# First adaptive matrix in two column halves, with the projection begun on the first four blocks

**Profile.** The page is one execution under the profiler, slowest core; times in us unless marked ns, Lnnn a source line. Parts: engine busy times, 40 slices in busy tenths (PEclk is TensorE's granted clock), DMA queues, the critical chain, the costliest instruction groups (busy, mean ns, idle before and its releaser), DMA issues.

```text
span 1426.1 us, 18340 instructions
## 1 busy us (share of the span) xinstructions
PE 1401.2 (98%) x6886; PEld 1136.4 (80%) x6886; DVE 1228.5 (86%) x1077; ACT 901.0 (63%) x800; POOL 51.2 (4%) x91
## 2 busy tenths in 40 slices
PE   5999999999999999999999999999999999999999
PEld 2774899996775888888888888888888888888886
DVE  3679777776887899999999899999899989999987
ACT  3173534342274677777777777777777777777774
POOL 0010000000000000000000000000000000000012
PEclk9999999999999999999999999999999999999999
DMA  9976669779618899999999999999999999999995
GB/s 367 400 318 215 246 226 361 266 271 379 242 57 326 308 370 352 377 393 391 346 397 396 340 396 393 367 370 393 393 342 397 395 341 396 393 372 364 394 391 148
DMA packets 195824, 484.50 MB, mean 340 GB/s; under 512 B 8926, under 2 KB 31684, under 8 KB 191684
## 3 DMA queue, kind: packets, MB, share of 16 engines
q1 hardware_dynamic: 187056, 451.17, 84.5%
q0 software_dynamic: 6480, 32.52, 6.1%
q10 hardware_dynamic: 2244, 0.22, 0.1%
HBM read 473.40 MB, written 10.49 MB: 339 GB/s over the span
## 4 chain that ended last, share of the span: by engine, by line
PE 93%; DVE 3%; DMA 2%; ACT 1%; issue 1%; SPq 0%; DVEq 0%; ACTq 0%
PE ps L1077 21%; PE ps L1079 21%; PE ps L1078 21%; PE ps L889 4%; PE ps L734 4%; PE ps L927 3%; PE ps L926 3%; PE ps L928 2%; DMA arena<-in_w_ada 2%; PE ps L1120 2%; PE ps L727 2%; PE ps L934 1%; PE ps L936 1%; PE ps L935 1%; PE ps L783 1%; PE ps L689 1%
## 5 line engine op out<-in xcount | busy, mean ns | idle before, releaser
L2003 DVE TENSOR_TENSOR split_r<-arena,split_r 128x2048 fp32r<-128x2048 f32 x336 | 763.4, 2288 | 62.2 <-ACT split_r L1408 61.6
L1408 ACT ACTIVATE split_r<-arena 128x2048 fp32r<-128x2048 f32 x334 | 640.2, 1917 | 125.4 <-PE ps L1079 122.1
L1077 PE MATMUL ps<-split_r,tokens_r 128*128 128x512 f32 x1280 | 505.4, 395 | 0.0
L1079 PE MATMUL ps<-split_r,tokens_r 128*128 128x512 f32 x1280 | 499.3, 390 | 0.0
L1078 PE MATMUL ps<-split_r,tokens_r 128*128 128x512 f32 x1280 | 498.3, 389 | 0.0
L1079 PEld LDWEIGHTS ps<-split_r,tokens_r 128*128 128x128 f32 x1280 | 240.2, 188 | 51.2
L1078 PEld LDWEIGHTS ps<-split_r,tokens_r 128*128 128x128 f32 x1280 | 240.6, 188 | 48.0
L1077 PEld LDWEIGHTS ps<-split_r,tokens_r 128*128 128x128 f32 x1280 | 240.4, 188 | 48.0 <-DVE split_r L2003 0.4
L926 PE MATMUL ps<-tokens_r,split_r 128*128 128x256 f32 x352 | 99.2, 282 | 0.2 <-DVE split_r L1843 0.2
L927 PE MATMUL ps<-hT_r,split_r 128*128 128x256 f32 x352 | 99.2, 282 | 0.0
L928 PE MATMUL ps<-tokens_r,split_r 128*128 128x256 f32 x352 | 98.5, 280 | 0.0
(11 more groups left out here) (361 smaller groups left out, 1320.5 us busy)
## 6 DMA issues: line engine op xcount, KB each, us to landing
arena<-in_moe_w_gate SPq DMA_DIRECT2D x57, 2048.0 KB, 10.6
arena<-in_moe_w_up SPq DMA_DIRECT2D x57, 2048.0 KB, 10.9
arena<-in_moe_w_down SPq DMA_DIRECT2D x56, 2048.0 KB, 10.3
arena<-in_w_ada POOLq DMA_DIRECT2D x10, 1536.0 KB, 10.1
arena<-in_w_ada SPq DMA_DIRECT2D x14, 1024.0 KB, 17.3
arena<-in_ffn_w_gate SPq DMA_DIRECT2D x11, 1024.0 KB, 6.6
arena<-in_ffn_w_up SPq DMA_DIRECT2D x11, 1024.0 KB, 13.1
arena<-in_ffn_w_down SPq DMA_DIRECT2D x11, 1024.0 KB, 14.7
```

Source lines behind the costliest of these rows:

```text
L1077: mm(out_, xh, h, start=first, stop=False, skip_group_check=True)
L1079: return mm(out_, xl, h, start=False, stop=last_, skip_group_check=True)
L1408: A(wh[:, j % SPLITS, :], piece_half(j), ACT.Copy).then_inc(sem("w_hi"), 1)
L2003: v.tensor_tensor(wl[:, j % SPLITS, :], piece_half(j), wh[:, j % SPLITS, :].bitcast(F32), ALU.subtract).then_inc(sem("w_lo"), 1)
```

**Old kernel.**

| | before |
|---|---|
| median of 3 runs | 1427.05 us (1426.17 to 1427.18) |
| profiled execution, its own time | 1427.69 us |
| its span | 1426.1 us |
| PE busy | 1401.2 us (98%) |
| DVE busy | 1228.5 us (86%) |
| ACT busy | 901.0 us (63%) |
| bytes moved by DMA | 484.50 MB, mean 340 GB/s |
| TensorE clock granted, mean | 0.999 |

**Reference program.**

```python
c_act = jax.nn.silu(c)
for l in range(DEPTH):
    shift, scale, gate = split(c_act @ w_ada[l, 0] + b_ada[l, 0], 3)
    h = _rms(x, norm_gain[l, 0]) * (1.0 + scale) + shift
    x = x + gate * _hybrid_mixer(h, ...)          # h @ w_in[l] first; attention and RG-LRU; @ w_out[l]
    shift, scale, gate = split(c_act @ w_ada[l, 1] + b_ada[l, 1], 3)
    h = _rms(x, norm_gain[l, 1]) * (1.0 + scale) + shift
    x = x + gate * (_swiglu(h, ...) if l == 0 else _moe(h, ...))   # top 2 of 8 experts
```

**Modification.** The 2,048 columns of the first matrix are loaded as two halves; each half holds the shift and scale columns of four blocks, in transfers of eight 128-row pieces with rows of two times 2 KB. The first half stands ahead of the first two pairs of w_in, the second half behind them. The first half is summed, turned and applied to blocks 0 to 3; the norm of blocks 4 to 7 is copied to `hT` unmodulated. The projection takes blocks 0 and 1, then TensorE sums the second half, goes on with blocks 2 and 3, and turns the sums to columns in between; VectorE modulates blocks 4 to 7 in place. The set-up tables of VectorE (`setup_tables`) move behind the first modulation. Of the second matrix's steps, k = 2 moves between the two attention outputs and k = 3 to the first tile's update, in front of k = 6; the transfers for k = 4, 5, 6 move to the end of the list's first part. The first subtraction for the dense channel mixer moves behind the updates of x.

```diff
-        fills = [("ada", 0, k, c, []) for k, c in enumerate(SS0)]
+        fills = [("first", 0, i, c, []) for i, c in enumerate(FIRST[0])]
         fills += [("win", 0, 0, SPLIT0, []), ("win", 0, 1, SPLIT0 + 1, [])]
-        fills += [("gate", 0, i, None, []) for i in range(7)]
+        fills += [("first", 1, i, c, []) for i, c in enumerate(FIRST[1])]
+        fills += [("gate", 0, i, None, {0: [("ada_row", 3), ("ada_red", 1)]}.get(i, [])) for i in range(4)]
         fills += [("win", 0, 2, SPLIT0 + 2, [])]
-        fills += [("ada", 1, 0, TOKENS, [("ada_row", 4)]), ("ada", 1, 1, 0, [])]
+        fills += [("gate", 0, i, None, {4: [("ada_row", 6)]}.get(i, [])) for i in range(4, 7)]
         fills += [("win", 0, 3, SPLIT0 + 3, [])]
-        fills += [("ada", 1, 2, 1, []), ("ada", 1, 3, 2, [])]
+        fills += [("ada", 1, 0, TOKENS, []), ("ada", 1, 1, 0, [])]
         fills += [("bias", 0, 0, None, [])]
         fills += [("small", 0, 0, None, [("wbd_zero", 1)])]
-        fills += [("ada", 1, 4 + c, c, [("ada_step", STEP0 + 1 + c)]) for c in range(3)]
+        fills += [("ada", 1, 2, 1, []), ("ada", 1, 3, 2, [])]
         fills += [("wout", 0, i, SPLIT0 + (0, 1, 3)[i], [("rec_ps", 2)] if i == 0 else []) for i in range(3)]
         fills += [("ada", 1, 7, SPLIT0 + 2, [])]
+        fills += [("ada", 1, 4 + c, c, [("ada_step", STEP0 + 1 + c)]) for c in range(3)]
...
+            def first_rows(h, i, bank):
+
+                w = part(place(wait_fill(pe, "first", h, i), CELL), 0, 3, 2, D // 2)
+                for j, k in enumerate(FIRST_KS[i]):
+                    for r in range(2):
+                        g0 = 32 * (2 * (k % 2) + r)
+                        last = mm(ps[g0:g0 + 32, bank, :], cpad[:, k, 31 - r:63 - r], w[:, j, r, :],
+                                  start=k < 2, stop=k >= KD - 2, skip_group_check=True)
                 last.then_inc(sem("ada_row"), 1)
...
+                    if l == 0 and i == 1:
+                        pe.wait_ge(sem("hT_act"), 3)
+                        for c in range(3):
+                            first_rows(1, c, 2)
+                    if l == 0:
+                        for k in pair:
+                            if k < 2:
+                                pe.wait_ge(sem("hT_act"), k + 1)
+                            else:
+                                pe.wait_ge(sem("hT_dve"), (1, 2, 4, 5, 6, 7)[k - 2])
...
                     for k in pair:
                         last = recurrent(0, k)
+                    if l == 0 and i == 1:
+                        pe.wait_ge(sem("row_sb"), 2)
+                        pe.wait_ge(sem("hT_dve"), 3)
+                        row_columns(rowbuf, 3).then_inc(sem("ada_red"), 1)
...
-                modulation(0)
+                first_modulation(0)
                 dve.wait_ge(sem("xT_ps"), 1)
-                dve.wait_ge(sem("mod"), 1)
-                for j in range(KD // 2, KD):
-                    last = v.tensor_scalar(hT[:, j, :], ps[:, j // 2, (j % 2) * SEQ:(j % 2 + 1) * SEQ],
-                                           adaA[:, 0, j:j + 1], adav[:, 0, j:j + 1], ALU.mult, ALU.add)
-                last.then_inc(sem("hT_dve"), 1)
+                for j in (2, 3):
+                    v.tensor_scalar(hT[:, j, :], ps[:, 1, (j - 2) * SEQ:(j - 1) * SEQ], adaA[:, 0, j:j + 1],
+                                    adav[:, 0, j:j + 1], ALU.mult, ALU.add).then_inc(sem("hT_dve"), 1)
+                v.tensor_copy(hT[:, 6:8, :].rearrange("p k n -> p (k n)"), ps[:, 3, :]).then_inc(sem("hT_dve"), 1)
+                setup_tables()
...
                 rope_tables(l)
                 if l == 0:
+                    first_modulation(1)
+                    dve.wait_ge(sem("hT_act"), 3)
+                    dve.wait_ge(sem("hT_dve"), 3)
+                    for j in range(4, KD):
+                        v.tensor_scalar(hT[:, j, :], hT[:, j, :], adaA[:, 0, j:j + 1], adav[:, 0, j:j + 1], ALU.mult,
+                                        ALU.add).then_inc(sem("hT_dve"), 1)
                     dve.wait_ge(sem("a_set"), 6)
                     v.tensor_copy(lone, cpad[:, ON_PE[0]:ON_PE[0] + 2, 31:63]).then_inc(sem("cpad"), 1)
                     steps("gate", 0, range(KD))
-                    steps("ada", 1, range(4))
+                    steps("ada", 1, range(2))
                     gate_broadcast(0, 2)
...
                 link(v.tensor_scalar(lr, lr, 0.5, 0.5, ALU.mult, ALU.add))
+                if l == 0:
+                    steps("ada", 1, (2,))
                 heads_out(1)
...
                     for half in range(2):
                         update(t, half, 0, rs[:, t:t + 1])
                     if l == 0:
-                        steps("ada", 1, (6 + t,))
+                        steps("ada", 1, (3, 6) if t == 0 else (7,))
...
                 update(0, 0, 1, rs[:, 4:5])
                 if l == 1:
                     low(0, 0)
-                else:
-                    dve.wait_ge(sem("f_hi"), 1)
-                    v.tensor_tensor(wl[:, 0, :], unit("g", 0), wh[:, 0, :].bitcast(F32), ALU.subtract)\
-                        .then_inc(sem("f_lo"), 1)
                 update(0, 1, 1, rs[:, 4:5])
                 update(1, 0, 1, rs[:, 5:6])
                 normalise(2 * l + 1, 0)
...
                 if l == 1:
                     evacuate_tile(3, 0)
                 else:
+                    dve.wait_ge(sem("f_hi"), 1)
+                    v.tensor_tensor(wl[:, 0, :], unit("g", 0), wh[:, 0, :].bitcast(F32), ALU.subtract)\
+                        .then_inc(sem("f_lo"), 1)
                     modulation(1)
                 normalise(2 * l + 1, 1)
```

More of the change, by code:

```diff
@@ L259, in trunk @@
         units.append(("d", CHUNKS - 1))
-        SS0 = (0, 1, 2, TOKENS, 5, 6, 7, 8)
+        FIRST = ((0, 1, 2), (6, 7, 8))
+        FIRST_KS = ((0, 1, 2), (3, 4, 5), (6, 7))
         STEP0 = KD + 1
-        fills = [("ada", 0, k, c, []) for k, c in enumerate(SS0)]
+        fills = [("first", 0, i, c, []) for i, c in enumerate(FIRST[0])]
         fills += [("win", 0, 0, SPLIT0, []), ("win", 0, 1, SPLIT0 + 1, [])]
-        fills += [("gate", 0, i, None, []) for i in range(7)]
+        fills += [("first", 1, i, c, []) for i, c in enumerate(FIRST[1])]
+        fills += [("gate", 0, i, None, {0: [("ada_row", 3), ("ada_red", 1)]}.get(i, [])) for i in range(4)]
         fills += [("win", 0, 2, SPLIT0 + 2, [])]
-        fills += [("ada", 1, 0, TOKENS, [("ada_row", 4)]), ("ada", 1, 1, 0, [])]
+        fills += [("gate", 0, i, None, {4: [("ada_row", 6)]}.get(i, [])) for i in range(4, 7)]
         fills += [("win", 0, 3, SPLIT0 + 3, [])]
-        fills += [("ada", 1, 2, 1, []), ("ada", 1, 3, 2, [])]
+        fills += [("ada", 1, 0, TOKENS, []), ("ada", 1, 1, 0, [])]
         fills += [("bias", 0, 0, None, [])]
         fills += [("small", 0, 0, None, [("wbd_zero", 1)])]
-        fills += [("ada", 1, 4 + c, c, [("ada_step", STEP0 + 1 + c)]) for c in range(3)]
+        fills += [("ada", 1, 2, 1, []), ("ada", 1, 3, 2, [])]
         fills += [("wout", 0, i, SPLIT0 + (0, 1, 3)[i], [("rec_ps", 2)] if i == 0 else []) for i in range(3)]
         fills += [("ada", 1, 7, SPLIT0 + 2, [])]
+        fills += [("ada", 1, 4 + c, c, [("ada_step", STEP0 + 1 + c)]) for c in range(3)]
         GATE = (((0, 1, 1, 2 * D), (1, 1, 2, 2 * D), (2, 1, TOKENS, 2 * D), (3, 1, 5, 2 * D), (4, 1, 6, 2 * D),
@@ L326, in trunk @@
             fills.append(("moe", 0, i, None, {0: [("rec_ps", 4)], 2: [("rec", 2)], 3: [("rg_ps", 4)], 5: [("wout_done", 13)]}.get(i, [])))
-        n_dma = {"ada": 1, "win": 1, "wout": 1, "small": 6}
+        n_dma = {"first": 1, "ada": 1, "win": 1, "wout": 1, "small": 6}
         landed, total = {}, {}
@@ L330, in trunk @@
             if kind in n_dma:
-                total[cell] = total.get(cell, 0) + 16 * n_dma[kind]
+                total[cell] = total.get(cell, 0) + 16 * (len(FIRST_KS[i]) if kind == "first" else n_dma[kind])
                 landed[kind, a, i] = (cell, total[cell])
@@ L436, in _ @@
         def _(sp):
-            sp.dma_start(x[:, :, :], x_in[0].rearrange("(t p) d -> p t d", p=P)).then_inc(sem("x_in"), 16)
+            sp.dma_start(x[:, :, :], x_in[0].rearrange("(t p) d -> p t d", p=P)).then_inc(sem("x_gate_in"), 16)
             def piece(i, e):
@@ L465, in _ @@
                 s = fill_sem(cell)
-                if kind == "ada":
+                if kind == "first":
+                    k0, n = FIRST_KS[i][0], len(FIRST_KS[i])
+                    src = w_ada[0, 0, k0 * P:(k0 + n) * P, 0:2 * D].rearrange("(k p) (s h n) -> p k s h n", p=P, s=2, h=2)
+                    dst = part(place(cell, CELL), 0, n, 2, D // 2)
+                    for j in range(n):
+                        sp.dma_start(dst[:, j, :, :], src[:, j, :, a, :]).then_inc(s, 16)
+                elif kind == "ada":
                     w = ada_cols(a)
@@ L470, in _ @@
                     dst, src = gate_piece(a, i)
-                    sp.dma_start(dst, src).then_inc(sem("gate_in"), 16)
```

(123 more changed lines are left out.)

**Forecast.** The prediction took transfers to bound the first 34 us, then TensorE's products, with VectorE's in-order work giving much back. Its terms, -7.9 + 0.6 + 5.1 = -2.2 us, led to 1425.2 us, range 1420.0 to 1429.0.

**Effect.** About level: a run takes 0.24% more time than it did.

| | before | after |
|---|---|---|
| median (13 runs each) | 1427.01 us (1425.61 to 1427.73) | 1429.88 us (1429.23 to 1431.52) |
| ratio to before, 95% interval | | 1.0024 (1.0016 to 1.0031) |
| span of the profiled execution | 1426.1 us | 1428.9 us |
| PE busy | 1401.2 us | 1401.9 us |
| DVE busy | 1228.5 us | 1229.7 us |

What follows compares the result with a forecast made beforehand.

Steps and rivals of the forecast that it cites:

- Blocks 4 to 7 start 7.9 us earlier.: Projection at the front: with the second half there at about 35.5 us, blocks 4 to 7 start near 46.3 us.
- The mark it started from: Projection at the front: blocks 4 to 7 start at 54.15 us before the change, after transfers that set the first 34 us.
- Step 2 between the attention outputs costs 0.6 us.: Attention: VectorE has 1.79 us of idle time there for the 2.35 us of step k = 2, about +0.6 us.
- The wait for k = 6 is about 5 us.: Behind the first output tile: the transfer, issued only when step 3 ends, takes an estimated 5 us while VectorE waits.
- The extra step and the moved subtraction cancel.: VectorE behind the first output tile: the extra step (+2.35 us) and the subtraction behind the updates (-2.29 us) cancel.
- The wait costs 5.1 us, through the next norm.: Behind the first output tile: VectorE's wait is not covered and delays the next norm, which TensorE needs, +5.1 us.
- Longer pauses may cost some tenths in clock.: TensorE: its longer pauses may cost some tenths of a us in clock, outside the sum.
- Later stages only shift along: Later stages of the kernel: they only shift in time with what comes before, with no further gain or loss.
- a 3 us gain with a 7 us wait: Strongest slower case: late second half and clock drops shrink the front's gain to 3 us, the wait grows to 7, 1431 us.

**Why the prediction was wrong.**

A step, below, is VectorE's multiply-add with one row block k of the second adaptive matrix. The main cause of the slowdown is one transfer, the rows for k = 6, that could be issued only after VectorE's step 3. Step 6, the next instruction on VectorE, needed it and waited 5.56 us. TensorE then stood 3.67 us before the last bank of the output projection, and its next eight products took 6.26 us in place of 3.46 us. With nothing changed but the cells of k = 5 and k = 6 exchanged, the wait, the pause and the slow products were gone, and the kernel took 1424.17 us, against 1426.7 us for the kernel before, measured beside it, and 1429.88 us with the change as it was made. The same late steps put into the kernel before, without the new front, cost it about 6 us (1433.04 us).

The forecast added up to -2.2 us; at the channel mixer +2.98 us were measured. Of the 5.2 us between them, 3.7 lie in the gain at the front, which was forecast too large, and 1.5 in the wait with what followed it, which was forecast too small. Point by point, with the steps of the forecast:

- **"Blocks 4 to 7 start 7.9 us earlier."** This step failed most. They started 4.16 us earlier (49.99 us against 54.15), so the term was mis-sized by 3.7 us, in two parts. The second half was forecast for 35.5 us by the mean rate of the kernel before and arrived at 38.1 us: 2.6 us. From there TensorE took 11.9 us, where the sum had 9.7 of products and about 1 of column sums: two pieces of such work were left, the sums of the half's last rows (1.06 us) and the turning of the sums into columns (0.8 us), and the products took 0.3 us more; together 1.1 us more than forecast.
- **The mark it started from.** The forecast took 54.15 us as the time that the transfers set. In that execution TensorE's clock had fallen to 0.50 from 31.2 to 33.6 us; in the kernel before with only the late steps moved, whose matrix landed at the same time, it was 1.00, and blocks 4 to 7 started at 53.32 us. Against that the new front won 3.3 us.
- **Why the half came late.** Loading the same matrix in 2 KB rows, and so in sixteen transfers in place of eight, delayed it by 1.1 us in the kernel before (29.50 against 28.39 us; 379 against 414 GB/s from 3 to 12 us). The Trainium skill, page "DMA: Bandwidth & Descriptors", Specifications, gives 512 B as the least transfer for full rate. Both row sizes lie above that, and the run was slower all the same; whether by its rows or by its number of transfers is not shown. The other 1.5 us are not settled: the changed kernel moved only 205 and 197 GB/s in two slices near 13 us, a dip that the 2 KB rows alone did not show (356 and 286), but that both other runs with the new front had. What caused it was not tried.
- **"Step 2 between the attention outputs costs 0.6 us."** Right: the gain fell from 4.16 to 3.57 us there.
- **"The wait for k = 6 is about 5 us."** Right: 5.56 us.
- **"The extra step and the moved subtraction cancel."** Right, as the run with the exchanged cells shows: from the row sums to the first product of the channel mixer TensorE needed 26.81 us, as before the change.
- **"The wait costs 5.1 us, through the next norm."** The kind was right, the size was 6.5 us, and a part of the way was missing. VectorE carried the wait to the norm and the modulation, as forecast: from the start of step 3 to the modulation it took 26.76 us (120.06 to 146.82), against 20.27 (120.14 to 140.41) with the cells exchanged. Of these 6.5 us, 5.56 are the wait and 0.86 a second wait, for TensorE. TensorE had met another wait, which the forecast did not have: the last output bank holds row sums that VectorE reads after step 7, so TensorE stopped in the middle of the projection. 3.67 us of pause and 2.80 us of slow products make 6.47 us, and so TensorE came last, by the 0.86 us that VectorE waited.
- **"Longer pauses may cost some tenths in clock."** They cost TensorE 2.8 us. The granted clock was 1.00 until the pause, 0.78 in it and 0.59 in the 6.26 us behind it; single products rose from 592 ns to at most 1,219 ns. The Trainium skill, page "TensorE: Matmul & The Clock Gate", Part 1, says that TensorE has two levels, 1.2 and 2.4 GHz, and drops to the lower one when idle. The trace agrees: 1,219 is 2.06 times 592. The kernel lost less than TensorE, by an estimate from these rows about 0.9 us: at full clock VectorE, late by its own wait, would have held the modulation for all but those 0.86 us. No run parts the two.
- **"Later stages only shift along."** Right: +2.98 us at the start of the channel mixer, +2.8 us at the end of the span.

The corrected sum is -4.16 + 0.59 + 6.55 = +2.98 us at the channel mixer. The forecast had weighed a 3 us gain with a 7 us wait only as its far side, and so its range ended too low.

**What to carry to other kernels.**

- When a step moves later on an in-order engine, follow also what its end frees: a load into the freed buffer can be issued only then, and a consumer right behind the step waits for the whole transfer (5.56 us for 1 MiB here). Give the freed buffer to the consumer that runs last; that exchange of two cells took the kernel from 1429.88 to 1424.17 us.
- Look for every wait of the bottleneck engine on the delayed one, also in the code, not only for the one that the chain of waits names in the kernel before: a wait that has slack there shows no row. Then price the pause with the slow products behind it, and count of that only what goes beyond the other engine's own delay (about 0.9 us of 2.8 here, by an estimate).
- An early start at the front is worth what the next in-order engine lets through: with VectorE's steps left in place it was worth nothing (1427.49 us against 1426.7).

**What the runs showed of the hardware that was not expected.**

- A pause of 3.67 us in a stage with TensorE otherwise busy cost TensorE another 2.8 us in clock, three quarters of the pause again. Even 2.17 us of idle time, in the profiled execution with the second matrix's steps put back and the new front kept, was followed by a granted clock below full speed: 16 products took 4.57 us in place of 3.62.
- The same code ran with and without a fall of the clock. At the front of the kernel before, short groups of products with pauses of about 0.5 us between them were followed by a granted clock of 0.50 from 31.2 to 33.6 us; with only the late steps moved, which leaves the front as it was, it stayed at 1.00, and the projection started 1.1 us earlier (33.67 against 34.75 us).
- Rows of 2 KB in sixteen transfers, in place of 8 KB in eight, with the same bytes, cost 1.1 us on 8 MiB at the start of the kernel.
